# The step products of the SSD scan: one GpSimd instruction a turn, or a GpSimd half and four ScalarE copies

### Which function is being tuned?

```python
# x (b,l,h,p), dt (b,l,h) f32, a (h,) f32 < 0, bm/cm (b,l,g,n); run forward and, reversed, backward
ac = jnp.moveaxis((dt * a).reshape(b, nc, SSD_CHUNK, h), 3, 1)
a_cs = jnp.cumsum(ac, axis=-1)
cb = jnp.repeat(jnp.einsum('bclgn,bcsgn->bcgls', cc, bc), hpg, axis=2)
y_diag = jnp.einsum('bchls,bhcls,bcshp->bclhp', cb, decay_matrix(a_cs), xc)   # exp(cs_l - cs_s), l >= s
y = (y_diag + y_off).reshape(b, l, h, p)
```

### What does the change do?

For turns 2 to 11 GpSimd makes the backward half alone, and ScalarE makes the forward half with four copies scaled by one column each, in its order behind the exponential of turn i-2 and the CD copies of turn i-1. TensorE waits for both. Turns 0 and 1 stay as they were.

```diff
                 pe.wait_ge(r_ready, i + 1)
+                if i >= 2:
+                    pe.wait_ge(rf_ready, i - 1)
                 r = steps_of[i % 2]
...
+            def dt_a_forward(i):
+                t, g = TURNS[i]
+                for h in range(HPG):
+                    col = 32 * t + HPG * g + h
+                    last = act_fn(steps_of[i % 2][:, h * P:(h + 1) * P], upper, ACT.Copy, scale=dtA[:, col:col + 1])
+                last.then_inc(rf_ready, 1)
...
                 act_fn(EW[:, i % 2, :], bank_of(("sc", i))[:, :], ACT.Exp).then_inc(drained(("sc", i))[0], 1)
                 if i + 1 < len(TURNS):
                     cb_dt(i + 1)
+                if i + 2 < len(TURNS):
+                    dt_a_forward(i + 2)
...
             def dt_a_steps(i):
                 t, g = TURNS[i]
-                if i >= 2:
-                    pool.wait_ge(*filled(("sc", i - 2)))
...
+            def dt_a_backward(i):
+                t, g = TURNS[i]
+                pool.wait_ge(*filled(("sc", i - 2)))
+                a = dtA[:, 32 * t + 16 + HPG * g:32 * t + 16 + HPG * g + HPG]
+                g_.tensor_tensor(steps_of[i % 2][:, 512:1024].rearrange("p (h l) -> p h l", h=HPG),
+                                 lower.unsqueeze(1).broadcast_to([P, HPG, P]),
+                                 a.unsqueeze(2).broadcast_to([P, HPG, P]), ALU.mult).then_inc(r_ready, 1)
...
             for i in range(2, len(TURNS)):
-                dt_a_steps(i)
+                dt_a_backward(i)
```

More of the change, by code:

```diff
@@ L283, in hybrid_trunk @@
         dtden_ready, xde_ready, st_upd = sems("dtden_ready", "xde_ready", "st_upd")
-        y_begun, r_ready, cd_ready, wm_ready, y_ready, yn_ready = sems("y_begun", "r_ready", "cd_ready", "wm_ready", "y_ready", "yn_ready")
+        y_begun, r_ready, rf_ready, cd_ready, wm_ready, y_ready, yn_ready = sems("y_begun", "r_ready", "rf_ready", "cd_ready", "wm_ready", "y_ready", "yn_ready")
         qa_ready, ckv_ready, kq_ready, kpe_ready = sems("qa_ready", "ckv_ready", "kq_ready", "kpe_ready")
```

### What does the profiler show before the change?

How to read it: one execution, slowest core, us unless ns; L and a number is a source line. 1 busy time by engine, 2 the same in 40 slices (tenths; PEclk the granted TensorE clock), 3 DMA queues, 4 the chain that set the end, 5 groups by cost and what they waited for, 6 DMA issues and landing times.

```text
span 2047.6 us, 30205 instructions
## 1 busy us (share of the span) xinstructions
PE 1900.1 (93%) x13083; PEld 1231.2 (60%) x13083; DVE 447.3 (22%) x968; ACT 383.5 (19%) x849; POOL 133.6 (7%) x123
## 2 busy tenths in 40 slices
PE   6999997999999999898988999989997899999994
PEld 3554555875555588554675453558643356878682
DVE  2540338220000000255433000201011011111131
ACT  2221224120000000453221110301112111212120
POOL 0000113000000000000002001110020102020202
PEclk8999998999999999996999999999999999999998
DMA  7674430224455533111064555996689988999995
GB/s 294 226 287 164 165 103 1 83 83 164 164 190 200 175 112 103 50 34 34 16 230 169 189 206 187 389 362 219 218 274 392 354 299 297 368 326 361 340 347 189
DMA packets 234280, 427.99 MB, mean 209 GB/s; under 512 B 17710, under 2 KB 88845, under 8 KB 233822
## 3 DMA queue, kind: packets, MB, share of 16 engines
q1 hardware_dynamic: 218640, 411.85, 57.4%
q0 software_dynamic: 11360, 12.43, 1.8%
q10 hardware_dynamic: 4142, 1.66, 0.3%
HBM read 427.48 MB, written 29.00 MB: 223 GB/s over the span
## 4 chain that ended last, share of the span: by engine, by line
PE 85%; DMA 6%; DVE 4%; issue 2%; SPq 1%; ACT 1%; another core or an unknown queue 0%; POOL 0%; DVEq 0%; POOLq 0%; ACTq 0%
PE bank L1028 24%; PE bank L796 11%; PE bank L557 11%; PE bank L1156 6%; PE bank L812 6%; PE bank L1121 5%; PE bank L604 4%; PE bank L673 2%; PE bank L1059 2%; DMA ring<-in_moe_w_gate_dram 2%; PE bank L463 2%; PE bank L521 2%; SPq L2343 1%; PE bank L842 1%; PE bank L887 1%
## 5 line engine op out<-in xcount | busy, mean ns | idle before, releaser
L1028 PE MATMUL bank<-ring,HTXN 128*32 128x384 f32 (+3 forms) x4352 | 418.2, 400 | 33.6 <-issue 24.0
L1028 PEld LDWEIGHTS bank<-ring,HTXN 128*32 128x32 f32 (+2 forms) x4352 | 295.2, 123 | 147.5 <-issue 113.1
L796 PE MATMUL bank<-HTXN,ring 128*128 128x384 f32 x704 | 231.9, 490 | 2.7 <-DVE HTXN L1639 2.7
L1237 ACT ACTIVATE arena<-bank 128x512 f32<-128x512 f32 (+2 forms) x294 | 132.9, 521 | 426.9 <-PE bank L1156 120.5
L796 PEld LDWEIGHTS bank<-HTXN,ring 128*128 128x128 f32 x704 | 133.6, 191 | 103.1 <-issue 13.8
L2126 DVE TENSOR_TENSOR arena<-arena,bank 128x512 f32<-128x512 f32 x120 | 76.7, 684 | 502.2 <-PE bank L1028 470.7
L557 PE MATMUL bank<-ring,HTXN 128*128 128x512 f32 (+4 forms) x528 | 153.8, 453 | 1.0 <-DVE HTXN L1961 1.0
L1567 ACT ACTIVATE arena<-bank 128x512 f32<-128x512 f32 x120 | 65.0, 599 | 384.5 <-PE bank L1028 383.4
L557 PEld LDWEIGHTS bank<-ring,HTXN 128*128 128x128 f32 x528 | 95.9, 190 | 58.2 <-issue 48.3
L1156 PE MATMUL bank<-ring,arena 128*64 128x512 f32 (+1 forms) x384 | 119.4, 609 | 8.2 <-DMA ring<-in_moe_w_down_dram 8.2
L812 PE MATMUL bank<-ring,arena 128*128 128x256 f32 x528 | 114.2, 379 | 0.0
(11 more groups left out here) (328 smaller groups left out, 1648.4 us busy)
## 6 DMA issues: line engine op xcount, KB each, us to landing
ring<-in_moe_w_gate_dram SPq DMA_DIRECT2D x64, 1024.0 KB, 7.3
ring<-in_moe_w_up_dram SPq DMA_DIRECT2D x64, 1024.0 KB, 7.2
ring<-in_moe_w_down_dram SPq DMA_DIRECT2D x64, 1024.0 KB, 7.1
ring<-in_w_mod_dram SPq DMA_DIRECT2D x24, 2048.0 KB, 11.8
arena<-in_moe_w_gate_dram SPq DMA_DIRECT2D x24, 1024.0 KB
arena<-in_moe_w_up_dram SPq DMA_DIRECT2D x24, 1024.0 KB, 7.3
arena<-in_moe_w_down_dram SPq DMA_DIRECT2D x24, 1024.0 KB, 7.2
ring<-in_w_in_dram SPq DMA_DIRECT2D x10, 2048.0 KB, 11.8
```

Of the source, the lines that this page charges most:

```text
L796: last = mm(bank[:, 0:TOK], w[:, k, m * P:(m + 1) * P], HT[:, k, :], start=(k == 0), stop=(k == KT - 1))
L1028: last = mm(bank[row:row + rows_, col:col + cn], xe[:, i, k, at:at + rows_], wt[:, c0:c0 + cn], start=(k == 0 and col == 0), stop=(k == KT ...
L1237: return act_fn(out, in_, ACT.Copy)
```

### How fast was the old version?

| what | us |
|---|---|
| time, median of 3 (lowest, highest) | 2043.67 (2042.37, 2047.55) |
| the profiled execution: time | 2047.55 |
| the profiled execution: span | 2047.6 |
| busy in the whole span: TensorE, VectorE, ScalarE, GpSimd | 1900.1, 447.3, 383.5, 133.6 |
| first and last start of the 12 step products | 191.4, 341.2 |
| busy from 300 to 345: TensorE, VectorE, ScalarE, GpSimd | 35.09, 42.07, 19.55, 18.52 |
| granted clock, 300 to 315, 315 to 330, 330 to 345 | 0.97, 0.80, 0.89 |

### Did it help?

Run time stayed within half a per cent, down by 0.38%.

| | before | after |
|---|---|---|
| time, median of 8 runs (lowest to highest), us | 2044.32 (2041.09 to 2047.96) | 2037.02 (2031.65 to 2043.79) |
| ratio, 95% interval | | 0.9962 (0.9946 to 0.9979) |
| the profiled execution: span, us | 2047.6 | 2037.0 |
| scan's stretch in it, us | 51.83 (297.48 to 349.31) | 44.79 (298.17 to 342.96) |

The scan's stretch runs from the start of the first decays on TensorE to the end of the last output products, both read from the chain of waits. It became 7.04 us shorter, which is the size of the 7.3 us between the medians. The two profiled spans differ by 10.6 us, but the scan ends only 6.35 us earlier in the second. It comes from one profiled execution of each kernel.

The account below looks back on a forecast made before the run. The prediction took VectorE, held beside GpSimd, as the pace of most scan turns. A gain of 5.3 us less about 1.2 for ScalarE's copies gave about 4 net and 2039.5 us, range 2034.5 to 2045.5.

Parts of the forecast that it names:

- What bounds the scan: In most scan turns VectorE sets the pace, busy 42 of 45 us, part of it lengthened beside GpSimd's step products.
- the eight pieces: Some eight VectorE stretches on the scan's chain, lengthened beside GpSimd by a mean 1.3 us, about 10.6 us together.
- The halving: Halving GpSimd's instruction in ten turns should halve the VectorE stretch beside it, so 5.3 of 10.6 us go.
- The instruction itself: GpSimd's step product of 1.92 us was expected to become about 0.97 us with half of the elements.
- ScalarE's price: Four copies a turn, 1.27 us, bring ScalarE to about 3.2 us; some four quick turns lose 0.3 each, about 1.2.
- The prediction's way to a slower kernel: Decays wait 2.5 us behind copies instead of 1.75; 0.8 in ten turns adds 8 us, time 2046.5; slower by over 0.3%: 0.09.
- The sum: Over the scan, 5.3 us gained less about 1.2 given back: net about 4 us, time 2039.5 us.
- What follows the scan: The part behind the scan, bound by TensorE, should start and end about 4 us earlier.

### Why was the prediction right, and where its size was off?

The main cause is that VectorE stands while GpSimd works, and that GpSimd now works for 10.8 us beside the turns instead of 19.2. The scan's stretch, from the first decays to the last output products, fell from 51.83 to 44.79 us. With GpSimd's full instruction put back into the changed kernel, the copies of ScalarE and TensorE's wait for them kept, it was 51.84 us.

**What bounds the scan.** The prediction took VectorE as the pace of most turns, lengthened by GpSimd. That held. The profile shows no engine waiting for GpSimd's products, before or after, so what their length costs comes through VectorE. Every multiply or accumulation that meets a step product (both take 0.69 us alone) ends 0.54 to 0.56 us after it, in seven cases before and five after. With GpSimd's products left out of turns 2 to 11 the multiply of VectorE takes 690 ns on average, with the half 813 and with the full instruction 1158; the accumulation of the states' outputs takes 692, 722 and 1715 ns. The additions that read PSUM stay at 0.68 us in all of them, also one that GpSimd works through from start to end. The Trainium skill, SBUF — State Buffer, section "Who interferes with whom", says that a VectorE instruction with two SBUF inputs contends with a GpSimd instruction that reads SBUF, and one with at most one SBUF input, outside certain modes, does not. The traces agree: 1715 against 692 ns for two SBUF inputs, 0.68 us unchanged for the one with its tensor in PSUM.

**The size of the gain, the step that was off.** The prediction took the excess of the lengthened VectorE pieces on the chain of waits as 10.6 us and halved them with GpSimd's instruction, so that 5.3 should go. The 10.6 was nearly right: the eight pieces exceed their own lengths by 11.2 us. The halving was the step that failed, as 3.4 us were left and 7.8 went. With GpSimd's half alone and no copies on ScalarE the stretch is 43.58 us, so 51.83 - 43.58 = 8.25 us went.

The hold, which is the time that VectorE loses beside GpSimd, was not proportional to GpSimd's time. Summed over the multiplies, the accumulations and the CD additions, in this order (count times mean above the mean without GpSimd), VectorE lost 11 x 0.468 + 4 x 1.023 + 45 x 0.109 = 14.1 us before and 12 x 0.123 + 4 x 0.030 + 48 x 0.082 = 5.5 us after. That is 14.1 / 19.2 = 0.73 us for each us of GpSimd before and 5.5 / 10.8 = 0.51 after.

The traces show where the difference arises. Where a step product falls on a group of four CD additions, the hold did halve, from 1.66 to 1.68 us (three cases before) to 0.79 to 0.82 (five after). Where it falls on a multiply or an accumulation, the hold fell from 1.32 us on average (seven cases) to 0.32 (five: 0.12, 0.12, 0.24, 0.31 and 0.81). In the four small ones, 0.58 to 0.92 us of GpSimd's instruction had passed before the next VectorE instruction with two SBUF inputs began, while VectorE waited, finished earlier work or read PSUM. A short instruction is nearly over by then, and one of 1.9 us is not: one such instruction before put 1.4 us onto the accumulation. The instruction itself did not quite halve, to 1.08 us on average and not 0.97.

A second part may have come through TensorE. The granted clock in the windows from 300 to 345 was 0.97, 0.80 and 0.89 before and 1.00, 0.89 and 1.00 after. The pieces of TensorE on the chain that ran wholly or in part at the lower level of 1.2 GHz, taken above their lengths at 2.4 GHz, come to about 3.1 us before and 1.7 after, so by this estimate about 1.4 us of the gain goes with the clock. The lower clock goes with TensorE's waits for VectorE: before, it had stood 3.40 us for a multiply when the slow pieces from 324.17 on began, and after, 1.82 us before those from 321.02 on. With GpSimd's full width put back the windows show 0.93, 0.84 and 0.89 again. No run held the clock by itself, so this share is read from the chain and not isolated. The shares don't add up to the gain, because other waits come onto the chain as these leave it.

**ScalarE's price.** The prediction gave back 1.2 us for the copies, 0.3 in each of some four quick turns late in the scan. The stretch with them is 44.79 - 43.58 = 1.21 us longer than without, but that the numbers agree is partly luck. ScalarE holds the chain from 325.6 to 333.0, in some three turns of 2.8 us, and by the end of this part the kernel with the copies is 0.46 us behind the one without. The other 0.75 come from the last GpSimd instruction, which falls on CD additions on the chain (1.94 us) with the copies and behind most of them (1.14) without. With GpSimd's full width put back the copies cost 0.01 us, as ScalarE then has more slack: in the whole scan it waits 6.7 us for VectorE's multiply before its CD copies, against 1.1 us in the changed kernel. The prediction's way to a slower kernel was that the copies would delay the decays by 0.8 us in each of ten turns. It did not show: in the changed kernel's trace no engine waits for the copies.

**The sum.** A net gain of 4 us was forecast, and the scan gained 7.0 and the median 7.3 (4.3 to 11.0 by the interval). The time of 2037.02 us lies in the range of 2034.5 to 2045.5, below the forecast of 2039.5, because 8.25 us went where the sum had 5.3. The largest chance, 0.64, was given to a change within 0.3%, and 0.27 to a faster kernel. The measured 0.38% is on the faster side, though its interval, 0.21 to 0.54%, has 0.3% inside it.

**What follows the scan** was expected to move up unchanged. The medians, 7.3 us apart, fit a scan that is 7.0 us shorter. In the profiled executions what stands behind the scan took 1698.3 us before and 1694.0 after, a difference that the spread of the executions (2041.09 to 2047.96 before) doesn't let one tell from none.

### What carries over to other kernels?

Where VectorE sets the pace and its operands are in SBUF, an instruction of GpSimd beside it costs VectorE time even if nobody waits for its result: compare the same VectorE instruction with and without GpSimd beside it. Moving a part of that work to an engine with slack can give more than its share, since a shorter instruction can pass while VectorE waits or reads PSUM, which a longer one outlasts. Price the receiving engine with the pace as it will be after the change: the copies were free while VectorE was held for as long as before, and the stretch was 1.2 us longer with them, of 8.25 gained, once it was not.

### What did the runs show that was not expected?

The first 8.4 us less of GpSimd (from the full instruction, 19.2 us, to the half, 10.8, with ScalarE's copies in both kernels) shortened the stretch by 7.05 us, or 0.84 us for each us. Leaving out the remaining 10.8 us as well gave 4.35, or 0.40 for each. In that last kernel TensorE's granted clock was 1.00 in all three windows. From 300 to 330 ScalarE was busier than VectorE (26.9 against 24.7 us of 30), while the chain of waits still ran through both, so ScalarE is no longer the engine with slack.
